# Rotary embedding in a fused decoder layer: the sine product on GpSimd, the cosine product and the sum as two steps of VectorE

## The diff under test

GpSimd multiplies `sw` by the sines (`rotate_sine`), VectorE's step `k`/`q` holds the cosine product only, and a new step `ka`/`qa` the sum; other steps of VectorE can stand between the two. Single buffers stay single: the next cosine product still waits for the sum before it. The positions of all engines are set anew, in pass A too; those of the loads on the DMA queue and of GpSimd's casts move most.

```diff
 AT / ONCE (positions; only their order on one engine counts)
     "dve": { "B": {
-            "k": (4.135, 6.701, 6.763, 8.675),
-            "q": (9.604, 11.971, 12.173, 12.808),
+            "k": (4.135, 5.701, 6.763, 8.675),
+            "q": (9.854, 11.971, 12.173, 12.808),
+            "ka": (4.535, 6.638, 7.663, 8.95),
+            "qa": (10.004, 11.992, 12.454, 13.358),
...
     "pool": {
+        ("sin", 4, "k", 0): 73, ("sin", 4, "k", 1): 75, ("sin", 4, "k", 2): 76, ("sin", 4, "k", 3): 77, ("sin", 4, "k", "s"): 78,
+        ("sin", 4, "q", 0): 80, ("sin", 4, "q", 1): 83, ("sin", 4, "q", 2): 83.5, ("sin", 4, "q", 3): 86,
+        ("sin", 4, "q", "s"): 88, ("sin", 5, "k", 0): 97, ("sin", 5, "k", 1): 99, ("sin", 5, "k", 2): 101,
...
+        ("ahead", 0): 75.5, ("ahead", 1): 79, ("ahead", 2): 81, ("ahead", 3): 82, ("ahead", 4): 83.25, ("ahead", 5): 89,
+        ("ahead", 6): 90.5, ("ahead", 7): 91, ("ahead", 8): 91.25, ("ahead", 9): 94, ("ahead", 10): 96, ("ahead", 11): 102.5,
+        ("in", "B", 0): 90, ("vm", "B", 0, 0): 91.5, ("vm", "B", 0, 1): 91.75, ("in", "B", 1): 99.5, ("vm", "B", 1, 0): 100,
...
@@ rotate on VectorE @@
                 if idx == "s":
                     e.wait_ge(s["d_css"], 16)
                     cos = csS[:, 0, None, :].to_broadcast([128, 4, 128])
-                    sin = csS[:, 1, None, :].to_broadcast([128, 4, 128])
                     view = h4
                 else:
                     e.wait_ge(s["d_cs"], 16 * (j - 3))
-                    cos, sin = CS[:, 0, :], CS[:, 1, :]
+                    cos = CS[:, 0, :]
                     view = lambda ap: ap
                 if n:
                     e.wait_ge(s["rot"], n)
                 e.tensor_tensor(out=view(T0), in0=view(bank[:]), in1=cos, op=ALU.mult).then_inc(s["ed"], 1)
-                e.tensor_tensor(out=view(sw[n % 2]), in0=view(sw[n % 2]), in1=sin, op=ALU.mult).then_inc(s["rt"], 1)
+
+            def rotate_add(j, grp, idx):
+                p = (j, grp, idx)
+                n = ROT[p]
                 if idx == "s":
...
@@ timetable of VectorE @@
                 elif w[0] in ("k", "q"):
                     rotate(w[1], w[0], w[2])
+                elif w[0] in ("ka", "qa"):
+                    rotate_add(w[1], w[0][0], w[2])
@@ GpSimd @@
+            def rotate_sine(j, grp, idx):
+
+                n = ROT[j, grp, idx]
+                e.wait_ge(s["sw"], n + 1)
+                if idx == "s":
+                    e.wait_ge(s["d_css"], 16)
+                    sin, view = csS[:, 1, None, :].to_broadcast([128, 4, 128]), h4
+                else:
+                    e.wait_ge(s["d_cs"], 16 * (j - 3))
+                    sin, view = CS[:, 1, :], lambda ap: ap
+                e.tensor_tensor(out=view(sw[n % 2]), in0=view(sw[n % 2]), in1=sin, op=ALU.mult).then_inc(s["rt"], 1)
+
...
+                elif w[0] == "sin":
+                    rotate_sine(w[1], w[2], w[3])
```

More of the change, by code:

```diff
@@ L297 @@
             "v": (11.983, 13.042, 14.012, 15.015),
-            "sc": (18.287, 18.292, 19.336, 20.502),
-            "kv": (20.353, 21.374, 22.192, 23.02),
-            "o": (22.005, 24.377, 24.829, 25.525),
+            "sc": (18.187, 18.192, 19.186, 20.402),
+            "kv": (20.353, 21.124, 22.092, 23.12),
+            "o": (22.005, 24.527, 24.829, 25.275),
         },
@@ L306 @@
             "g": (12.091, 13.011, 14.002, 14.909),
[L307 to L311, removed]
+            "kv": (15.787, 17.287, 18.934, 19.445),
+            "sc": (16.441, 17.084, 18.566, 19.94),
+            "o": (20.446, 21.362, 26.741, 27.051),
+            "ctr": (22.258, 23.592, 27.703, 27.786),
+            "ms": (23.7, 25.698, 28.472, 29.623),
         },
@@ L315 @@
         "A": {
[L316 to L319, removed]
+            "f": (-0.673, 1.149, 1.286, 2.073),
+            "q": (2.882, 3.705, 4.086, 6.776),
+            "g": (9.694, 10.28, 11.571, 12.531),
+            "sq": (21.58, 24.154, 24.263, 24.442),
             "ln": (11.757, 11.839, 13.04, 13.391),
-            "ex": (12.253, 13.069, 13.099, 16.913),
-            "root": (29.177,),
+            "ex": (12.003, 13.069, 13.099, 16.913),
+            "root": (30.677,),
         },
         "B": {
[L325 to L331, removed]
+            "k": (2.507, 4.287, 5.194, 7.047),
+            "q": (8.182, 9.452, 9.632, 11.344),
+            "g": (14.799, 14.84, 15.161, 15.613),
+            "kv": (15.628, 15.729, 16.437, 18.52),
+            "copy": (20.659, 21.87, 25.428, 27.193),
+            "sq": (21.937, 23.916, 27.984, 28.651),
+            "root": (23.86, 24.27, 29.71, 30.839),
         },
@@ L335 @@
         "A": {
[L336 to L342, removed]
+            "v": (13.807, 14.846, 15.738, 15.977),
+            "scan": (11.159, 12.03, 15.189, 15.814),
+            "qk": (12.65, 15.209, 15.234, 17.284),
+            "sc": (17.898, 18.069, 19.328, 21.135),
+            "kv": (20.391, 21.529, 22.638, 22.788),
+            "gate": (24.107, 24.905, 25.955, 26.074),
+            "norm": (32.507, 32.711, 35.9, 37.369),
         },
         "B": {
-            "v": (1.479, 1.963, 2.149, 3.931),
-            "k": (4.135, 6.701, 6.763, 8.675),
-            "q": (9.604, 11.971, 12.173, 12.808),
-            "kv": (12.701, 18.795, 19.501, 19.696),
-            "sc": (15.314, 15.358, 18.007, 19.742),
-            "norm": (25.463, 26.369, 29.635, 30.525),
+            "v": (1.579, 1.963, 2.049, 3.931),
+            "k": (4.135, 5.701, 6.763, 8.675),
+            "q": (9.854, 11.971, 12.173, 12.808),
+            "ka": (4.535, 6.638, 7.663, 8.95),
+            "qa": (10.004, 11.992, 12.454, 13.358),
+            "kv": (14.101, 16.095, 18.401, 18.596),
+            "sc": (15.514, 15.808, 18.307, 19.942),
+            "norm": (25.963, 26.869, 30.135, 30.525),
         },
@@ L366 @@
         ("v", 0, "s"): 16.42, ("scans",): 16.85, ("qks",): 19.55, ("v", 4, "s"): 69.1, ("k", 4, "s"): 73.3, ("q", 4, "s"): 78.55,
-        ("ssc", "A"): 22.2, ("sintra", "A"): 24.3, ("ssc", "B"): 81.75, ("sintra", "B"): 82.45, ("norms", "A"): 59.7,
-        ("smu", "B"): 113.9, ("norms", "B"): 118.85,
[2 rows of a table added]
     },
     "sp": {
-        ("turn", 0, 0): 29, ("turn", 0, 1): 30, ("turn", 1, 0): 40, ("turn", 1, 1): 41, ("turn", 2, 0): 64.25,
-        ("turn", 2, 1): 64.5, ("turn", 3, 0): 77.25, ("turn", 3, 1): 83.5, ("turn", 4, 0): 89.5, ("turn", 4, 1): 98.25,
@@ L373 @@
[L373 to L377, removed]
@@ L378 @@
-        ("load", 3): 3, ("load", 4): 4, ("load", 5): 5, ("load", 6): 6, ("load", 7): 7, ("load", 8): 8, ("load", 9): 9,
-        ("load", 10): 10, ("load", 11): 11, ("load", 12): 12, ("load", 13): 13, ("load", 14): 14, ("load", 15): 15,
-        ("load", 16): 16, ("load", 17): 17, ("load", 18): 18, ("load", 19): 19, ("load", 20): 20, ("load", 21): 21,
[7 rows of a table removed]
-        ("load", 42): 70.75, ("load", 43): 74, ("load", 44): 75, ("load", 45): 75.25, ("load", 46): 77, ("load", 47): 77.5,
-        ("load", 48): 80, ("css",): 81, ("cs", 0): 83, ("nsa",): 91.625, ("s0in", "B", 0): 85.5, ("s0in", "B", 1): 91.75,
@@ L390 @@
-        ("ahead", 0): 87.5, ("ahead", 1): 91.5, ("ahead", 2): 93, ("ahead", 3): 95, ("eps",): 112.188, ("ahead", 4): 97,
-        ("ahead", 5): 99.5, ("ahead", 6): 100, ("ahead", 7): 100.625, ("ahead", 8): 102, ("ahead", 9): 103, ("ahead", 10): 108.25,
[4 rows of a table removed]
-        ("ahead", 12): 132, ("ahead", 13): 133, ("ahead", 14): 133.25, ("ahead", 15): 135, ("first",): 136, ("nsb",): 137,
+        ("turn", 0, 0): 29, ("turn", 0, 1): 31.219, ("turn", 1, 0): 36.75, ("turn", 1, 1): 44.5, ("turn", 2, 0): 64.25,
+        ("turn", 2, 1): 64.5, ("turn", 3, 0): 82, ("turn", 3, 1): 83.5, ("turn", 4, 0): 91, ("turn", 4, 1): 99.062,
@@ new lines @@
+        ("turn", 5, 0): 113.156, ("turn", 5, 1): 116, ("turn", 6, 0): 124.305, ("turn", 6, 1): 129.5, ("turn", 7, 0): 133.688,
+        ("turn", 7, 1): 134.125, ("turns", "A"): 33.25, ("turns", "B"): 100.562, ("out", 0, 0): 40.5, ("out", 0, 1): 48.406,
+        ("out", 0, 2): 48.625, ("out", 0, 3): 55.797, ("out", 1, 0): 64, ("out", 1, 1): 65, ("out", 1, 2): 68.25,
+        ("out", 1, 3): 75.5, ("out", 2, 0): 84, ("out", 2, 1): 88.5, ("out", 2, 2): 89.5, ("out", 2, 3): 100.5,
+        ("out", 3, 0): 108, ("out", 3, 1): 108.469, ("out", 3, 2): 109.25, ("out", 3, 3): 113.125, ("load", 0): 0, ("load", 1): 1,
@@ new lines @@
+        ("load", 2): 2, ("load", 3): 3, ("load", 4): 4, ("load", 5): 5, ("load", 6): 6, ("load", 7): 7, ("load", 8): 8,
+        ("load", 9): 9, ("load", 10): 10, ("load", 11): 11, ("load", 12): 12, ("load", 13): 13, ("load", 14): 14,
+        ("load", 15): 15, ("load", 16): 16, ("load", 17): 17, ("load", 18): 18, ("load", 19): 19, ("load", 20): 20,
+        ("load", 21): 21, ("load", 22): 21.5, ("load", 23): 21.75, ("load", 24): 24.125, ("s0in", "A", 0): 18.5,
[5 rows of a table added]
```

(19 more changed lines are left out.)

## The program it belongs to

```python
def rope(x, pos):
    ang = pos[:, None] * inv[None, :]
    x1, x2 = x[..., :half], x[..., half:]
    return concatenate([x1 * cos - x2 * sin, x1 * sin + x2 * cos], -1)

qr = rope(heads_b(qb), pos)
kr = rope(heads_b(kb), pos) * (B_HEAD_DIM ** -0.5)
o_b, s_b_new = gated_recurrence(qr, kr, heads_b(vb), logd, s_b)   # chunked: scores, intra, state
```

## Where the time went without the edit

| | |
|---|---|
| median of the runs | 1068.88 us (1068.2 to 1223.12) |
| profiled execution | 1076.51 us, span of its slowest core 1075.0 us |
| cores | 1058.4 to 1075.0 us, granted clock 0.955 (cores 0, 1) to 0.984 |
| PE busy | 986.9 us (92%) |
| DVE (VectorE) busy | 676.3 us (63%) |
| ACT (ScalarE) busy | 346.7 us (32%) |
| POOL (GpSimd) busy | 320.8 us (30%) |
| pass B, 212 to 404 us | PE 172.1, DVE 138.3, POOL 66.4 us busy of 192 |

### One profiled run, no edit

How to read it: one execution, slowest core, us unless ns; L and a number is a source line. 1 busy time by engine, 2 the same in 40 slices (tenths; PEclk the granted TensorE clock), 3 DMA queues, 4 the chain that set the end, 5 groups by cost and what they waited for, 6 DMA issues and landing times.

```text
span 1075.0 us, 17345 instructions; the slowest of 8 cores (1058.4 to 1075.0 us)
## 1 busy us (share of the span) xinstructions
PE 986.9 (92%) x5188; PEld 484.0 (45%) x5188; DVE 676.3 (63%) x1087; ACT 346.7 (32%) x652; POOL 320.8 (30%) x266
## 2 busy tenths in 40 slices
PE   4887889879989987799999999999999999999987
PEld 1443434345444433344445445454454464344543
DVE  0287787885767777788854344565443444777875
ACT  1556364443557683322111111111111111233332
POOL 4524553235243222032244001331013000243444
PEclk9999978778999999899999999999999999999999
DMA  9834855747533365476677101643024000233343
GB/s 273 283 85 128 197 151 152 194 120 187 134 114 98 99 177 130 103 174 172 164 184 194 57 1 42 194 121 115 1 59 125 1 1 10 55 103 101 101 108 104
DMA packets 103291, 129.31 MB, mean 120 GB/s; under 512 B 66336, under 2 KB 71840, under 8 KB 103200
## 3 DMA queue, kind: packets, MB, share of 16 engines
q1 hardware_dynamic: 67296, 119.27, 37.9%
q10 hardware_dynamic: 35904, 8.92, 5.0%
HBM read 94.87 MB, written 17.83 MB: 105 GB/s over the span
## 4 chain that ended last, share of the span: by engine, by line
PE 74%; DVE 10%; issue 5%; DMA 4%; ACT 4%; POOL 2%; DVEq 1%; SPq 0%; ACTq 0%; POOLq 0%
PE psb L1647 15%; PE psb L1634 14%; PE psb L1665 14%; PE psb L701 8%; PE psb L692 6%; PE psb L1611 5%; PE psb L1686 5%; DMA R<-wl 2%; PE psb L776 1%; PE psb L1692 1%; DMA R<-xT 1%; DVE LF L1180 1%; PE psb L789 1%; DVE st L1816 1%; DVE SQ L1237 1%
## 5 line engine op out<-in xcount | busy, mean ns | idle before, releaser
L1665 PE MATMUL psb<-wds,actb 128*128 128x512 bf16 x748 | 179.1, 381 | 4.5 <-DVE actb L1880 2.8
L1634 PE MATMUL psb<-hT,wgs 128*128 128x512 bf16 (+2 forms) x880 | 180.1, 348 | 2.9 <-ACT sgt L1763 2.9
L1647 PE MATMUL psb<-hT,wus 128*128 128x512 bf16 (+2 forms) x880 | 181.1, 349 | 0.1
L1880 DVE TENSOR_TENSOR actb<-sgt,psb 128x512 bf16<-128x512 f32 (+2 forms) x110 | 66.7, 606 | 170.1 <-PE psb L1647 158.5
L1891 DVE TENSOR_TENSOR R<-psb,R 128x512 f32<-128x512 f32 x204 | 137.6, 688 | 46.9 <-PE psb L1665 38.0
L1763 ACT ACTIVATE sgt<-psb 128x512 f32<-128x512 f32 (+2 forms) x110 | 58.4, 531 | 327.8 <-PE psb L1634 311.6
L1634 PEld LDWEIGHTS psb<-hT,wgs 128*128 128x128 bf16 x880 | 85.8, 98 | 85.3 <-issue 3.8
L1647 PEld LDWEIGHTS psb<-hT,wus 128*128 128x128 bf16 x880 | 86.5, 98 | 77.7 <-issue 2.8
L1946 POOL TENSOR_TENSOR rs<-t2a,cm 128x1 f32<-128x1 f32 x34 | 43.9, 1291 | 248.1 <-DVE t2a L1821 248.1
L1665 PEld LDWEIGHTS psb<-wds,actb 128*128 128x128 bf16 x748 | 73.1, 98 | 87.2 <-issue 6.6
L701 PE MATMUL psb<-R 128*128 128x512 bf16 x384 | 97.5, 403 | 2.2 <-DVE EB L1236 2.2
(11 more groups left out here) (179 smaller groups left out, 1307.5 us busy)
## 6 DMA issues: line engine op xcount, KB each, us to landing
stage<-wl SPq DMA_DIRECT2D x23, 512.0 KB, 5.2
stage<-wd SPq DMA_DIRECT2D x22, 512.0 KB, 5.2
stage<-wg SPq DMA_DIRECT2D x20, 512.0 KB, 4.9
stage<-wu SPq DMA_DIRECT2D x20, 512.0 KB, 5.5
xsl<-xp SPq DMA_DIRECT2D x16, 512.0 KB, 4.2
yp<-R SPq DMA_DIRECT2D x16, 512.0 KB, 3.2
stage<-xT SPq DMA_DIRECT2D x10, 512.0 KB, 5.1
R<-wl SPq DMA_DIRECT2D x9, 512.0 KB, 8.5
```

The costliest lines, as they stand in the source:

```text
L1634: r = e.matmul(ps[B_G][:, 0:n], lhsT=wgs[G % 2][:, k, hs(c)], rhs=hT[:, k, t0:t0 + n], start=(k == 0), stop=(k == 7))
L1647: r = e.matmul(ps[bank][:, 0:n], lhsT=wus[G % 2][:, k, hs(c)], rhs=hT[:, k, t0:t0 + n], start=(k == 0), stop=(k == 7))
L1665: r = e.matmul(ps[B_D[q]][:], lhsT=actb[(G * NB + b) % 2][:, c, hs(t - BTILES[b][0])], rhs=wds[G % 2][:, c, half(q)], start=(c == 0), stop ...
L1880: e.tensor_tensor(out=actb[(G * NB + b) % 2][:, c, 0:n], in0=sgt[m % 2][:, 0:n], in1=ps[u_bank(G, m)][:, 0:n], op=ALU.mult).then_inc(s["ac ...
```

## Forecast, written ahead of the run

TensorE was taken to set the pace in pass B, busy 172 of 192 us. From 1068.9 us, 4.5 gained and 3 lost gave about 1067.5 us, 8 in 10 between 1056 and 1083.

## On the chip

Run time went up by 0.98%.

The kernel became slower by 1%: 1080.69 us median (1079.36 to 1081.81) against 1068.54 us for the kernel before in the same comparison. The ratio on record is 1.0098, 95% interval 1.0078 to 1.0118, or 10.5 us; the two medians lie 12.2 us apart. This mean scatters by 1 to 2 us from one execution to the next.

The account below looks back on a forecast made before the run.

Parts of the forecast that it names:

- VectorE sheds 26 us, and nearly all of it becomes idle time: Pass B: 34 products of 0.68 us in most cases, 26.2 us in all, leave VectorE, nearly all becoming idle time.
- mutual stretching of the two engines: VectorE and GpSimd stretch each other on SBUF operands (sine product's mean 0.77 us against 0.68); taken as about even.
- Half of 6.9 us of bank waits and 1 us of mask waits are gained: Pass B: TensorE waits less for VectorE to free product banks, and for the masks behind; 4 to 5 us gained.
- GpSimd's order costs 2 to 4 us: Pass B, worst at iteration 4's query rotation: sine products stand behind casts in GpSimd's in-order queue; 2 to 4 us lost.
- The reshuffled orders are worth 0, 5 us either way: New orders of pass A and of the loads: taken as 0, with 5 us either way.
- The strongest way to the other side: A late load holds GpSimd's queue in three or four places, each stalling rotation and banks 5 to 8 us; about 1092 us.

## Looking back

### Why the prediction was wrong

The prediction was 1067.5 us, 1.4 us faster than before, in 1056 to 1083; the kernel took 1080.69 us, 10.5 us or 1.0% slower than before (interval 0.8 to 1.2%). The range held it, the sign was missed.

The main cause is twofold, and both parts were measured. The new orders of all engines cost about 6 us: with the sine product put back on VectorE and every position of after kept, the kernel is still at 1.0057 times before (1.0017 to 1.0096). And GpSimd being full costs the rest and what the lighter VectorE would have given: with the product cut to a quarter the kernel falls to 1.0032 (1.0 to 1.0064), 7 us under after, and a filler of idle arithmetic behind each quarter product takes it back to 1.0092 (1.0064 to 1.012).

The two parts don't add up. By the mean span of the cores that kept their usual clock, over all executions (1064.2 us before, 1075.8 after), the new orders alone cost 7.5 us, the sine products moved to GpSimd with the other engines' orders of before cost 9.2 us, and both together cost 11.6 us. A part of this shows in TensorE's granted clock, whose mean on these cores was 0.9805 before, 0.9775 after and 0.974 with the products moved alone. The 0.003 between before and after make about 3 us of 1064 (an estimate, as if TensorE set the pace all the time). No run shows why the clock was lower.

Point by point:

- **VectorE sheds 26 us, and nearly all of it becomes idle time.** It shed 24.8 us of products on core 2, but its busy time fell by 13.4 us only (14.2 on the median of the cores). The prediction took the mutual stretching of the two engines as even; this step failed. With the product cut to a quarter VectorE's busy time was 9 us lower still (654.8 against 663.7 us on the median of the cores), so most of what is missing is stretching beside GpSimd's longer product. VectorE's sums, which read two SBUF tiles, went from 733 to 897 ns for keys and from 863 to 904 for queries on that median, while the cosine product with a PSUM operand stayed at 687 to 688 on core 2. The Trainium skill, "SBUF — State Buffer", section "SBUF: two separate sides", says that a VectorE instruction with two SBUF inputs and a GpSimd instruction that reads SBUF exclude each other for the whole instruction. The trace agrees: a sum that began at 283.52 us during GpSimd's products, which ended at 284.57, took 1.60 us, and each of four such sums of 1.47 to 1.67 us on core 2 ended about 0.55 us after a sine product of GpSimd.
- **Half of 6.9 us of bank waits and 1 us of mask waits are gained.** The wait for a bank fell from 9.0 to 6.4 us on core 2 and from 8.4 to 6.7 on the median of the cores; on core 1, from which the 6.9 us were read, it stayed at 6.9. The direction was right, the size about 2 us where 3.5 was put. The mask waits fell from 4.8 to 3.9 us on core 2. With the engine moved and no room between product and sum the bank waits were 12.6 us.
- **GpSimd's order costs 2 to 4 us.** The mechanism was right and the term too small: full against quarter product is 7 us, and 9.9 us in pass B of the profiled executions. The place was wrong too. It was expected at the weight casts of iteration 4, but pass B lost nothing there (48.5 us from the masks of iteration 3 to those of iteration 4, 50.0 before); the loss came in iterations 5 to 7, where sample values and sine products alternate and can hold up each other. The sums waited 14.9 us for GpSimd. TensorE's wait for the sample values grew from 1.2 to 3.5 us, but its wait for VectorE at the same matmul fell from 4.4 to 2.8, so these two alone don't make the loss.
- **The reshuffled orders are worth 0, 5 us either way.** This was the term most in error, put at nothing: with the sine product back on VectorE the new orders alone measured +6 us by the ratio and +7.5 by the mean span. Pass A's new positions alone, in the kernel before, cost 4 us (1.0039, 1.0018 to 1.006); VectorE came to the samples' scan 4.8 us before its input was there, and TensorE stood 3.6 us behind it. Order changes of this size can't be read off a diff, but they can be given a wider range than their own gain.
- **The strongest way to the other side: a late load holds GpSimd's queue, each time the rotation stalls by 5 to 8 us and all banks with it, 1092 us.** This did not happen. The longest single wait of a sum for GpSimd on core 2 was 2.9 us, and the longest of TensorE for a bank 2.4 us. Short holds in the same queue did.

What stays open: of GpSimd's share, the part of its queue and the part of the stretched VectorE instructions weren't run apart. The filler raised VectorE's busy time by about 5 us on the median of the eight cores (654.8 to 660.0) and TensorE's wait for the sample values from 0.8 to 5.7 us on core 2, while the time rose by about 6 us, so either may carry it. Why pass A's old positions gave nothing back in the kernel after (1.011, 1.0049 to 1.017) isn't settled either; the granted clock from 212 to 410 us was 0.96 there against 0.97 in after. And the feed-forward phase, from first residual to the end, took about 3 us more than before on the median of cores 2 to 7 (671 against 668). On the mean of the eight cores the granted clock from 900 to 950 us was 0.97 in every profile with GpSimd's products, and 0.99 to 1.00 in the three with VectorE's. That is an observation, with no cause shown.

### What to carry to other kernels

Work moved from a VectorE busy 63% of the time to a GpSimd that is "30% busy" isn't free if GpSimd serves another chain in the same stretch: here it was the sample values, and the filler showed that even work nobody waits for cost 6 us. Charge the moved work to everything that stands behind it in the receiving queue, and take as relieved only what the giving engine keeps after the two have stretched each other (13 of 25 us here). When a change comes with new orders for every engine, run the orders without the change, and the change without the orders: here each alone cost most of the loss (7.5 and 9.2 of 11.6 us), and the new orders that were made to suit the change gained nothing over the old ones.

### What was not expected of the hardware

- A VectorE product or sum with two SBUF operands of 128x512 took 0.68 us at its shortest and up to 1.75 us beside GpSimd, while the cosine product with one PSUM operand held 0.69 us on the mean of 32. Moving a product to GpSimd thus slowed VectorE's unrelated SBUF work.
- GpSimd's f32 product of two 128x512 tiles takes 1.33 us against 0.71 us on VectorE, a ratio of 1.86. The Trainium skill, "GPSIMD Engine Reference", section "Elementwise — side-by-side cycle accounting", gives 1.96 for 2048 columns; the trace agrees roughly, with 1.86 for 512 columns.
- The fixed part of GpSimd's product is small: it took 482 ns for 128 columns and 1329 ns for 512, so about 200 ns by a straight line through both (an estimate).
